# Order of the row dots and row sums, and where GpSimd waits for the first choice

**Profiler page.** The page is one execution under the profiler, slowest core; times in us unless marked ns, Lnnn a source line. Parts: engine busy times, 40 slices in busy tenths (PEclk is TensorE's granted clock), DMA queues, the critical chain, the costliest instruction groups (busy, mean ns, idle before and its releaser), DMA issues.

```text
span 4886.6 us, 69704 instructions
## 1 busy us (share of the span) xinstructions
PE 4705.0 (96%) x26002; PEld 4159.5 (85%) x26002; DVE 3271.8 (67%) x5833; ACT 1959.2 (40%) x3600; POOL 1967.9 (40%) x1290
## 2 busy tenths in 40 slices
PE   7999999999999999999999999999999999999999
PEld 4666799878988898999976668999899889899998
DVE  2865432118999857888858654321689997588887
ACT  3344432333655543333333444323346555323322
POOL 1300133216667773333323002332357778533333
PEclk9999999999999999999999999999999999999999
DMA  7100022356799999999920001222468999999997
GB/s 276 57 31 1 28 75 74 120 219 229 262 323 346 359 345 357 364 365 366 365 103 32 27 1 38 75 72 70 143 215 330 337 338 362 348 359 358 359 355 282
DMA packets 386412, 1070.79 MB, mean 219 GB/s; under 512 B 36288, under 2 KB 171584, under 8 KB 384832
## 3 DMA queue, kind: packets, MB, share of 16 engines
q1 hardware_dynamic: 216800, 537.08, 30.4%
q0 software_dynamic: 111168, 406.90, 23.3%
q10 hardware_dynamic: 58144, 122.87, 6.4%
HBM read 940.58 MB, written 125.47 MB: 218 GB/s over the span
## 4 chain that ended last, share of the span: by engine, by line
PE 71%; DVE 19%; DMA 2%; ACT 2%; issue 2%; DVEq 1%; POOL 1%; ACTq 0%; POOLq 0%; SPq 0%
PE PS L1043 26%; PE PS L605 19%; PE PS L997 13%; PE PS L748 3%; PE PS L776 3%; DVE AR L1800 3%; DVE AR L1487 2%; DVE AR L1789 2%; PE PS L1019 2%; DVE WR L1789 2%; PE PS L760 1%; PE PS L594 1%; PE PS L718 1%; DVE HT L1789 1%; DVEq L1704 1%
## 5 line engine op out<-in xcount | busy, mean ns | idle before, releaser
L1043 PE MATMUL PS<-HB,VR 128*128 128x448 f32 x6144 | 1259.5, 367 | 6.6 <-DVE HB L1845 6.6
L1043 PEld LDWEIGHTS PS<-HB,VR 128*128 128x128 f32 x6144 | 1154.7, 188 | 111.4 <-issue 7.3
L1905 POOL TENSOR_TENSOR UR<-WR,UR 128x1024 fp32r<-128x1024 f32 x316 | 760.1, 2406 | 683.9 <-ACT UR L1198 507.6
L605 PE MATMUL PS<-HR,UR 128*128 128x320 f32 (+1 forms) x5952 | 912.5, 312 | 19.3 <-POOL UR L1905 11.4
L605 PEld LDWEIGHTS PS<-HR,UR 128*128 128x128 f32 x5952 | 883.1, 189 | 50.0 <-issue 34.1
L997 PE MATMUL PS<-HR,UR 128*128 128x448 f32 x4128 | 892.0, 369 | 14.3 <-POOL UR L1905 8.7
L997 PEld LDWEIGHTS PS<-HR,UR 128*128 128x128 f32 x4128 | 767.2, 189 | 73.7 <-POOL UR L1905 9.5
L1413 ACT CAST VR<-HT 128x1024 fp32r<-128x1024 f32 x256 | 268.6, 1049 | 844.5 <-PE PS L1043 842.0
L1832 DVE TENSOR_TENSOR VR<-HT,VR 128x1024 fp32r<-128x1024 f32 x256 | 313.8, 1226 | 247.2 <-ACT VR L1413 242.2
L997 PE MATMUL PS<-HR 128*128 128x448 f32 x2016 | 440.9, 369 | 1.7 <-ACT AR L1318 1.7
L1976 POOL DMA_INDIRECT HX<-in_vtab,AR x192 | 237.9, 1239 | 408.9 <-DVE HX L1860 372.2
(11 more groups left out here) (246 smaller groups left out, 6467.6 us busy)
## 6 DMA issues: line engine op xcount, KB each, us to landing
WR<-in_uT SPq DMA_DIRECT2D x256, 512.0 KB, 5.3
HT<-in_vtab SPq DMA_DIRECT2D x256, 512.0 KB, 7.6
activations<-AR ACTq DMA_DIRECT2D x256, 224.0 KB, 5.4
gates_by_expert<-AR ACTq DMA_DIRECT2D x128, 448.0 KB, 7.4
HW<-activations SPq DMA_DIRECT2D x256, 224.0 KB, 5.7
WR<-gates_by_expert SPq DMA_DIRECT2D x64, 896.0 KB, 8.6
AR<-in_ada SPq DMA_DIRECT2D x40, 1024.0 KB, 7.4
WR<-in_wgate SPq DMA_DIRECT2D x64, 640.0 KB, 3.9
```

The lines of the kernel that those rows point to most:

```text
L605: last = pe.matmul(out(lo, hi), part(w, c), whole(h, c, lo, hi), start=start and i == 0, stop=stop and i == 2)
L1043: last = pe.matmul(bank(d, DENSE), VR[:, m % 4, w, P * d:P * d + P], HB[:, (m + 1) % 3, h, 0:DENSE], start=m == 0 and i == 0, stop=m == E1 ...
L1905: nc.gpsimd.tensor_tensor(dst, src, high.bitcast(F32), ALU.subtract).then_inc(sem_, 1)
```

**Starting point.**

| What | Value |
|---|---|
| median of 3 runs | 4892.17 us |
| the profiled execution, its span | 4888.38 us, 4886.6 us |
| TensorE busy | 4705.0 us (96%) |
| VectorE busy | 3271.8 us (67%) |
| GpSimd busy | 1967.9 us (40%) |
| TensorE's granted clock, mean | 0.986 |
| chain that ended last, by engine | PE 71%, DVE 19% |
| layer 0: tile 9's low half, start and length | 1126.43 us, 2.41 us |
| layer 0: first of six gathers asked (after 5.24 us of waiting for the choice) | 1134.07 us |
| layer 0: tile 10's and 11's low half, start | 1141.44 us, 1143.76 us |
| layer 0: later low halves start every | 4.85 us |
| VectorE, L1789, idle until a gather of `u` rows landed, both layers | 15.7 us |

**Reference program.**

```python
def _peer(h, wq, subkeys, u_tab, v_tab):
    x = h.reshape(n, D)
    q = (x @ wq).reshape(n, PEER_HEADS, 2, PEER_HALF)
    s = jnp.einsum('nhpd,hpkd->nhpk', q, subkeys).astype(jnp.float32)
    sv, si = lax.top_k(s, PEER_TOPK)
    cand = (sv[:, :, 0, :, None] + sv[:, :, 1, None, :]).reshape(n, PEER_HEADS, PEER_TOPK * PEER_TOPK)
    cv, ci = lax.top_k(cand, PEER_TOPK)
    ...
    def blk(args):
        xc, ec, gc = args
        u = jnp.take(u_tab, ec, axis=0)
        a = jax.nn.gelu(jnp.einsum('cd,ckd->ck', xc, u), approximate=False)
        v = jnp.take(v_tab, ec, axis=0)
        return jnp.einsum('ck,ckd->cd', gc * a, v)
```

**Change tried.** The list takes the 128 context jobs first and then the 64 own ones, for the dots and for the sums. GpSimd waits for the first choice and asks for the first six gathers behind tile 11's low half instead of tile 9's.

```diff
-JOBS = sorted([(k, 0, k) for k in range(PICKS)] + [(20 + (k + 0.5) * (PICKS - 20) / OWN, 1, k) for k in range(OWN)])
-JOBS = [(own, k) for _, own, k in JOBS]
+JOBS = [(0, k) for k in range(PICKS)] + [(1, k) for k in range(OWN)]
...
                 for n in range(2, E1):
                     low_u(n)
-                    if n == 9:
+                    if n == 11:
                         pool.wait_ge(picked, l * TILES + 1)
                         for k in range(2):
                             pool.wait_ge(ss_out[k], 32 * (l + 1))
                         for _ in range(ROWS):
                             dotted_rows(next(rows))
                             asked += 1
-                    while n > 9 and asked < len(JOBS) and DOT_AT[asked - ROWS] // DC + 1 <= n:
+                    while n > 11 and asked < len(JOBS) and DOT_AT[asked - ROWS] // DC + 1 <= n:
                         dotted_rows(next(rows))
                         asked += 1
```

**Outcome.** The kernel now needs 1.2% less time.

The kernel after takes 4845.27 us (median of 4 runs, 4831.89 to 4854.11), the kernel before, with one more run added to its three, 4898.61 us. The ratio of the runs is 0.9881, 95% interval [0.9853, 0.9909]: faster by about 58 us, by the interval 45 to 72 us of 4892 (the two medians differ by 53 us). Beside the experiments further down the kernel before took 4902.57 us (median of 21), and their ratios are to those runs; one of the 21, a slow one of 5895.70 us at a granted clock of 0.73, stands in no ratio. The profiled execution of the kernel after is the slowest of its four (4854.11 us), that of before nearly the fastest of its own (4888.38 us), so the two spans differ by only 34 us.

What follows compares the result with a forecast made beforehand. TensorE was taken to bound the expert part, except where it waits for GpSimd's first choice and for a full VectorE. Gains of 8 + 22 = 30 us gave 4862 us, between 4843 and 4886.

Steps and rivals of the forecast that it cites:

- GpSimd's wait behind tile 11: GpSimd's first choice and six requests, moved behind tile 11: about 8 of TensorE's 8.7 us wait, both layers, should go.
- VectorE's relief turns into TensorE's time: Batches with choices: 40 own dots leave, 25 us less for VectorE per layer, 10 to 12 us of it counted for TensorE.
- The discount for choice parts that come in lumps: Batches with choices: because choice parts come in lumps, only 10 to 12 of TensorE's 14.6 us wait per layer counted.
- The last third has room for the own dots: Last third: it gets VectorE's 25 us; VectorE was busy 54 of 70 us there, some 40 us of room in 200.
- The order of the sums changes no duration: Sums of context and own jobs: their new order was taken to change no duration.
- The way to the other side: 64 packed own dots collide more with GpSimd's low halves, up to 2.2 us each; TensorE loses: about 4910 us.
- The sum: Whole kernel: 8 us from GpSimd's wait plus 22 us from VectorE's relief, 30 us gained.

**Why the prediction was right in its causes and short in its size.**

The main cause of the measured outcome: VectorE makes the choices of the last three token tiles while it also makes dots, and is full there. A dot for the own tokens reads two SBUF inputs and stood still beside GpSimd's low half (its making of the low part of a `u` tile) most times that the two met: 2.36 us in the mean against 1.22 for those that did not. In the old order 38 of 64 own dots in each layer lay ahead of the last choice part, and took 20.8 and 19.1 us more in the two layers than at 1.21 us each, so one-hots came late and TensorE waited for them. With all context jobs first, the own dots come behind the choices, where VectorE has room, and TensorE gained 20.0 and 18.1 us there. With the order alone changed, the stretch from the first one-hot product to the first `v` matmul fell from 630.9 and 628.1 us in the two layers to 610.3 and 610.6; with the old order kept and the own dots fed from PSUM, so that none can be blocked, it fell to 607.5 and 609.3.

- **GpSimd's wait behind tile 11, counted as 8 us in both layers: right.** With the wait moved alone, the stretch that holds it gained 10.5 us, the next one lost 3.5, and 7.0 us were left; in the whole change the stretch that holds it gained 9.3. TensorE's wait for GpSimd fell from 8.7 to 2.5 us, so about 6 of the 8 us show there; the six requests now begin at 1141.43 us in layer 0, right behind tile 11's low half, with no wait for the choice.
- **VectorE's relief turns into TensorE's time, counted as 10 to 12 us per layer: the right mechanism, and the term that was too small.** It brought 20.0 us in layer 0 and 18.1 in layer 1. Two steps of it failed, this one and the next point's. This one is the size of TensorE's loss: I took it as 14.6 us per layer, half of the 29.2 us that the matmuls of the one-hot product waited for ScalarE, and used it as a ceiling. But the weight loads in front of those matmuls waited 43.1 us too, 72.3 us together in the two layers, though parts of that overlap. Counting work avoids the question: from 1300 to 1650 us of layer 0 the kernel before started 567 + 514 + 524 + 256 = 1861 matmuls, the kernel after 568 + 569 + 568 + 286 = 1991, in the same mix; 130 matmuls at 350 / 1991 = 0.176 us are 22.9 us, not 15. VectorE's relief, counted as 25 us, was about 20 (the 20.8 and 19.1 us above), and nearly all of it reached TensorE (20.0 and 18.1).
- **The discount for choice parts that come in lumps: wrong.** I took 2.6 to 4.6 us per layer off the 14.6 because relief in one place might not reach another. None of that wait stayed: TensorE's matmuls have 0.0 us of idle time before the one-hot products after the change (their weight loads 6.8 us in both layers). This fits an engine that carries its relief forward, so that what VectorE saved early in the stretch was there when a lump of choice parts came: from 1300 to 1400 us of the kernel before, 12 own dots already took 8.6 us too long and TensorE lost nothing yet (567 matmuls), and from 1400 us on it did (514). It was not tried by itself.
- **The last third has room for the own dots: right.** VectorE's busy time rose from 54.1 to 57.5 us in a window of 70, and TensorE lost nothing.
- **The order of the sums changes no duration: right as far as seen.** With the order alone changed the `v` stretch took 622.4 and 636.2 us in the two layers, against 624.1 and 634.7 before.
- **The way to the other side, own dots packed together that meet more low halves: it did not come.** 38 of 64 met one in layer 0 after the change, 35 before, and those that did took 2.11 us in the mean, less than the 2.36 before. Packed among the choices, where VectorE is full, such a block did cost the gain: with the own jobs directly behind the 20th context job the kernel took 4892.76 us (ratio to before 0.9988, interval up to 1.0004).
- **The sum.** 30 us were forecast; the stages show 47.4, and the ratio 58 us with an interval from 45 to 72. What lies between 47 and 58 is within that interval. Faster by over 1% was given 0.12, and the measured 1.19% is on that side, though its interval reaches 0.91%. On the scale of the 4892.17 us that the forecast started from, 0.9881 is 4834 us, below the range's lower end of 4843: two layers at 20.0 and 18.1 us instead of 11 are 16 us of the 28 us between 4862 and 4834, the first wait's stretch 1 us more, and the other 11 us stand in no stage.

**What to carry to other kernels.**

Where two engines share the load behind a third, look at each instruction form's longest duration beside its shortest: a form that is sometimes two or three times as long may be blocked by a neighbour. Sort its instructions by what the neighbour ran meanwhile; if that is it, its place in the program, or one input moved from SBUF to PSUM, can be worth as much as the whole time that it stands blocked. Put such instructions where their engine has room, and keep the ones that can't be blocked for the stretch where it is full. Take TensorE's loss in a stretch from the number of matmuls per window against an undisturbed window, not from the waits of the matmuls alone.

**What the runs showed of the hardware that was not expected.**

The `v` stretch, 3072 matmuls on the same shapes, took one of two lengths, whatever the order of the jobs. In the six profiled executions (before, after, order alone, wait alone, own dots from PSUM, own jobs packed) layer 0 took 624.1, 634.8, 622.4, 624.0, 624.0 and 636.2 us, layer 1 634.7, 634.7, 636.2, 623.9, 636.3 and 624.0 us: 622 to 624 or 635 to 636 us, at a granted clock of 0.99 or 1.00 in windows inside both. Within one execution they can differ, as in the kernel before; these windows of it are 300 us of the `v` stretch in layer 0 and in layer 1:

```profile
1860.00:2160.00 300.00, 300.00 (x1482) 278.00 (x1481) 254.61 (x278) 94.04 (x124) 115.85 (x93) 1.00 0.99 365
...
4250.00:4550.00 300.00, 300.00 (x1454) 272.49 (x1453) 250.02 (x275) 91.32 (x121) 115.53 (x91) 1.00 0.98 359
```

1482 matmuls against 1454, 2% apart, and TensorE waited for nothing in either window. In the longer one each matmul began 206 or 207 ns after the one before it; in the shorter one these steps lay between 199 and 207 ns, 203 in the mean. What chooses the length was not found. It is worth about 11 us per layer, a fifth of this change's effect, and it hid 10.7 us of the gain in the pair of profiles; the stretches that the change touches had to be compared one by one.

A gather request of GpSimd did not block an own dot (1.20 to 1.22 us in all 23 cases in layer 0 of the kernel before). Of the 400 low halves of that execution only 8 took over 2.6 us, at a median of 2.41 and a longest of 3.46 us, four of the 8 beside an own dot, while VectorE's own dots beside them took up to 4.03 us: it was mostly VectorE that paid for a meeting, even in six meetings in which its dot had started first.
